# Normalisation sums taken from the projection output, a first stage with sums on 128x4 numbers, and a new VectorE order in gated linear attention

**Profile.** How to read it: one execution, slowest core, us unless ns; L and a number is a source line. 1 busy time by engine, 2 the same in 40 slices (tenths; PEclk the granted TensorE clock), 3 DMA queues, 4 the chain that set the end, 5 groups by cost and what they waited for, 6 DMA issues and landing times.

```text
span 2716.4 us, 35911 instructions
## 1 busy us (share of the span) xinstructions
PE 2622.1 (97%) x12876; PEld 2127.0 (78%) x12876; DVE 1154.7 (43%) x2091; ACT 1001.0 (37%) x1602; POOL 1036.7 (38%) x442
## 2 busy tenths in 40 slices
PE   6999998999999999999999999999999999999998
PEld 4788887777777688888888888888666667888887
DVE  6544226675444214654413644123444456422212
ACT  4222236353444444322333332223554335322221
POOL 0444452233333245344454444452221224444443
PEclk9999998999999899899999999999999999999999
DMA  6555431122222223355532554332111222223232
GB/s 259 204 194 196 132 117 50 55 69 73 86 84 81 81 94 138 106 194 196 186 124 70 178 190 158 101 124 100 47 46 57 84 71 95 84 93 100 93 108 94
DMA packets 78570, 313.31 MB, mean 115 GB/s; under 512 B 9072, under 2 KB 11888, under 8 KB 69008
## 3 DMA queue, kind: packets, MB, share of 16 engines
q1 hardware_dynamic: 65520, 238.22, 26.6%
q10 hardware_dynamic: 12960, 73.86, 7.6%
HBM read 309.91 MB, written 2.13 MB: 115 GB/s over the span
## 4 chain that ended last, share of the span: by engine, by line
PE 84%; DVE 7%; issue 5%; ACT 3%; POOL 0%; DMA 0%; DVEq 0%; ACTq 0%; SPq 0%; POOLq 0%
PE bank L1735 23%; PE bank L1737 23%; PE bank L1736 23%; PE bank L1776 2%; PE bank L1777 2%; PE bank L1778 2%; PE pair L1946 1%; PE pair L2012 1%; PE bank L2022 1%; PE bank L2030 1%; PE bank L2166 1%; DVE h_lo L1170 1%; DVE lev L1395 1%; DVE lev L1394 1%; PE bank L2150 1%
## 5 line engine op out<-in xcount | busy, mean ns | idle before, releaser
L536 POOL TENSOR_TENSOR w_lo<-raw,w_hi 128x1024 fp32r<-128x1024 f32 x414 | 1018.8, 2463 | 1627.4 <-ACT w_hi L580 1566.2
L580 ACT ACTIVATE w_hi<-raw 128x1024 fp32r<-128x1024 f32 x420 | 444.0, 1059 | 1115.7 <-PE bank L1737 1088.9
L1735 PE MATMUL bank<-h_hi,w_hi 128*128 128x512 f32 x2064 | 833.6, 404 | 5.5 <-POOL w_lo L536 4.0
L1737 PE MATMUL bank<-h_hi,w_lo 128*128 128x512 f32 x2064 | 807.5, 391 | 0.0
L1736 PE MATMUL bank<-h_lo,w_hi 128*128 128x512 f32 x2064 | 806.1, 391 | 0.0
L1735 PEld LDWEIGHTS bank<-h_hi,w_hi 128*128 128x128 f32 x2064 | 389.9, 189 | 98.7 <-issue 17.1
L1737 PEld LDWEIGHTS bank<-h_hi,w_lo 128*128 128x128 f32 x2064 | 388.6, 188 | 83.3
L1736 PEld LDWEIGHTS bank<-h_lo,w_hi 128*128 128x128 f32 x2064 | 389.5, 189 | 77.0 <-issue 4.1
L1735 PE MATMUL bank<-act_hi,w_hi 128*128 128x512 f32 x616 | 239.6, 389 | 0.0
L1736 PE MATMUL bank<-act_lo,w_hi 128*128 128x512 f32 x616 | 239.6, 389 | 0.0
L1737 PE MATMUL bank<-act_hi,w_lo 128*128 128x512 f32 x616 | 239.6, 389 | 0.0
(11 more groups left out here) (391 smaller groups left out, 3047.1 us busy)
## 6 DMA issues: line engine op xcount, KB each, us to landing
raw<-slabs_dram SPq DMA_DIRECT2D x420, 512.0 KB, 3.5
adaw<-ada_dram ACTq DMA_DIRECT2D x62, 1024.0 KB, 7.0
ada<-ada_dram SPq DMA_DIRECT2D x8, 1024.0 KB, 20.3
x<-xt_dram SPq DMA_DIRECT2D x4, 512.0 KB, 8.6
adaw<-ada_dram SPq DMA_DIRECT2D x2, 1024.0 KB, 24.4
fneg<-fneg_scratch ACTq DMA_DIRECT2D x4, 512.0 KB, 3.7
sq<-fneg_scratch ACTq DMA_DIRECT2D x4, 512.0 KB, 3.4
w<-w_dram SPq DMA_DIRECT2D x1, 2048.0 KB, 8.0
```

Source lines behind the costliest of these rows:

```text
L536: nc.gpsimd.tensor_tensor(wl[s][:], raw[s][:], wh[s][:], ALU.subtract).then_inc(lo_done, 1)
L580: nc.scalar.activation(wh[s][:], raw[s][:], ACT.Copy).then_inc(hi_done, 1)
L1735: MM(out, wh[s][:, k], a, start=first and j == 0, stop=False)
L1737: ins = MM(out, wl[s][:, k], a, start=False, stop=end and j == len(tiles) - 1)
```

**Starting point.**

| what | value |
|---|---|
| time, median of 3 | 2719.94 us (2714.86 to 2720.46) |
| profiled execution: time, span | 2718.3 us, 2716.4 us |
| TensorE busy | 2622.1 us (97%) |
| VectorE, ScalarE, GpSimd busy | 1154.7, 1001.0, 1036.7 us |
| granted TensorE clock, mean | 0.983 |
| TensorE share of the chain that ended last | 84% |
| TensorE matmuls in a steady 20 us stretch (100 to 120 us) | 90, busy 20.00 us, clock 1.00 |
| 400 to 420 us (first boundary): TensorE busy, clock | 17.84 of 20 us, 0.83 |
| 1080 to 1100 us (second boundary): TensorE busy, clock | 16.64 of 20 us, 0.77 |
| 460 to 480 us (linear attention): TensorE busy, clock | 15.64 of 20 us, 0.91 |

**Computes.**

```python
def rmsnorm(x, g):
    return x * lax.rsqrt(jnp.mean(x * x, axis=-1, keepdims=True) + EPS) * g

def first_block(x, c, ...):
    mods = jax.nn.silu(c) @ w_ada + b_ada             # sh1, sc1, gt1, sh2, ...
    h = rmsnorm(x, g_pre[0]) * (1 + sc1) + sh1
    x = x + 0.5 * gt1 * rmsnorm(swiglu(h, ...), g_post[0])
    h = rmsnorm(x, g_pre[1]) * (1 + sc2) + sh2
    x = x + gt2 * rmsnorm(token_mixer(h, ...), g_post[1])   # gated linear + forgetting attention
    h = rmsnorm(x, g_pre[2]) * (1 + sc3) + sh3
    x = x + 0.5 * gt3 * rmsnorm(swiglu(h, ...), g_post[2])
    return x

def second_block(h, c, ...):                          # no norm on what a branch returns
    u = rmsnorm(h, norm1) * (1 + sc1) + sh1
    h = h + 0.5 * gt1 * swiglu(u, ...)
    h = h + gt2 * mixer(rmsnorm(h, norm2) * (1 + sc2) + sh2, ...)
    h = h + 0.5 * gt3 * swiglu(rmsnorm(h, norm3) * (1 + sc3) + sh3, ...)
    return rmsnorm(h, final_norm)
```

**Change tried.** At the three double boundaries the sum of the new x squared is no longer taken from the new x: with y scaled by one number r per token, sum((x + r y)^2) = sum(x^2) + r sum(2xy) + r^2 sum(y^2). VectorE accumulates sum(y^2), sum of the gained y squared and sum(2xy) while the output tiles appear, TensorE reduces all three in one go, and VectorE and ScalarE work on two numbers per partition and half (`new_sum`). VectorE then updates x and scales it for the next stage in one pass (`norms`); the low part of h moves from VectorE to GpSimd (`h_low`), which no longer adds squares; the third slab of the next stage is interleaved with the first two. In the first stage VectorE adds the squares, TensorE reduces them to 128x4 numbers, and the modulations of a tile are computed between the tiles before; four of the modulation pieces of the first feed-forward network move from its beginning to its end. In linear attention VectorE makes four levels' products, then alternates masked copies and the other levels, and gates a head's output inside the next head.

```diff
 # GpSimd
+            def h_low(p, half):
+                for n in range(KT):
+                    pool.wait_ge(hh_done, done + n + 1)
+                    nc.gpsimd.tensor_tensor(hl[:, n, hc], xr[:, n, hc], hh[:, n, hc], ALU.subtract).then_inc(h_done, 1)
-            pool.wait_ge(ada0_acc, 2 * ADA0)
-            for c in ONCE:
-                low(c)
...
                 if TWO[b]:
-                    sum_squares(b, 0)
+                    h_low(b, 0)
 # ScalarE: split_h, boundary
-                    nc.scalar.activation(hh[:, n, halves(half)], scratch(n), ACT.Identity, bias=...).then_inc(hh_done, 1)
+                    ins = nc.scalar.activation(hh[:, n, hc], xr[:, n, hc] if TWO[p] else scratch(n), ACT.Identity, bias=shift)
+                    if TWO[p]:
+                        ins = nc.scalar.activation(xr[:, n, hc], xr[:, n, hc], ACT.Identity, bias=shift)
+                    ins.then_inc(hh_done, 1)
...
-                    new_squares(b, 0, range(now))
+                    std_new(b, 0)
 # VectorE, boundary
+            def new_sum(b, half):
+                V.tensor_copy(sums[:, 0:4], sums_at(half)[:, 2:6])
+                recip(ev, c0)
+...
+            def norms(b, half, among=None):
+                for pair in range(0, KT, 2):
+                    for n in (pair, pair + 1):
+                        V.tensor_tensor(scratch(n), y[:, n, hc], rows[:, 0:HALF], ALU.mult).then_inc(y_done, 1)
+                    if pair == 0:
+                        recip(ev + 1, 4 + 2 * half)
+                    for n in (pair, pair + 1):
+                        V.tensor_tensor(x[:, n, hc], x[:, n, hc], scratch(n), ALU.add).then_inc(x_done, 1)
+                    if pair == KT - 2 and among:
+                        new_sum(b, 1)
+                    for n in (pair, pair + 1):
+                        V.scalar_tensor_tensor(xr[:, n, hc], x[:, n, hc], pre_a[:, n:n + 1], rows[:, HALF:T], ALU.mult, ALU.mult)\
+                            .then_inc(u_done, 1)
+                    if pair == 2 and among:
+                        among()
 # VectorE, output tiles of a double boundary
+                            V.scalar_tensor_tensor(ST[:], acc[(m + t) % 2][:], post_x[:, t:t + 1], x[:, t], ALU.mult, ALU.mult)
+                            V.tensor_tensor(ssacc[:], ssacc[:], squared(t), ALU.add)
+                            V.scalar_tensor_tensor(yyacc[:], squared(t), post_s[:, t:t + 1], yyacc[:], ALU.mult, ALU.add)
+                            V.tensor_tensor(xyacc[:], xyacc[:], ST[:], ALU.add).then_inc(ssadd, 1)
...
-                    recip(ev, 0)
-                    post(b, m, 0, ev, SC1)
-                    recip(ev + 1, 4)
-                    norm_h(b, 0, ev + 1, SC1, lambda: recip(ev + 2, 2))
-                    post(b, m, 1, ev + 2, ST)
-                    recip(ev + 3, 6)
-                    norm_h(b, 1, ev + 3, ST)
+                    half_sums(b, m, 0)
+                    new_sum(b, 0)
+                    norms(b, 0, lambda: half_sums(b, m, 1))
+                    norms(b, 1)
 # VectorE, linear attention
-                for l, b in enumerate(LEVELS):
-...
-...
+                for l in range(4):
+                    product(l)
+                if i:
+                    gla_gated(m - 6, i - 1)
                 for l in range(len(LEVELS) + 1):
                     V.copy_predicated(adiag[:], ...)
+                    if l + 4 < len(LEVELS):
+                        product(l + 4)
+                    if l == 1 and i:
+                        gla_low(i - 1)
+                    if l == 3:
+                        across()
+                    if l == 4:
+                        values()
 # VectorE, first stage
-            mods(0)
-            low(0)
-            ...
-            for n in range(2, KT):
-                if n == 2:
-                    scaled_x(n)
-                mods(n)
-                if n < KT - 1:
-                    scaled_x(n + 1)
-                h_low(n)
+            for n in range(2, KT):
+                total = V.tensor_tensor(ssacc[:], ssacc[:], y[:, n], ALU.add)
+            mods(0, 0)
+            V.reciprocal(rcol[:, 0:TT], rcol[:, 0:TT]).then_inc(x_std, 1)
+            mods(0, 1)
+            ...
+            for n in range(1, KT - 1):
+                scaled_x(n + 1)
+                mods(n + 1, 0)
+                h_low(n)
+                mods(n + 1, 1)
+                set_pre(n + 1)
 # TensorE, boundary and head
+                if TWO[b]:
+                    pe.wait_ge(half_summed, 2 * (b - 1) + half + 1)
+                    for q, a in enumerate((ssacc, yyacc, xyacc)):
+                        for t in range(2):
+                            ins = MM(sums_at(half)[:, 2 * q + t:2 * q + t + 1], a[:, t0 + P * t:t0 + P * (t + 1)], ones[:, 0:1], start=True, stop=True)
-                if TWO[b]:
-                    sum_new(b, 0)
+                if TWO[b] and per == 1:
                     spread(ev + 1, 4, SC1)
+                if TWO[p]:
+                    in_step(0, 2, {2: lambda: sum_out(p, 1), 5: lambda: spread(ev + 2, 2, ST, 0), 7: lambda: spread(ev + 3, 6, ST)})
+                    rest(3, 0, {})
+                    in_step(1, 2, {})
+                    rest(3, 1, {2: after} if after else {})
 # modulations of the first feed-forward network
-ADA_FIRST = [0, 24, 46, 64]
-ADA_LATE = (22, 23)
+ADA_FIRST = [-4, 24, 46, 64]
+ADA_LATE = (18, 19, 20, 21, 22, 23)
```

More of the change, by code:

```diff
@@ L93 @@
 SQUARES = _counts(PLAIN)
-SSADD = _counts([max(t - 1, 0) for t in PLAIN])
+SSADD = _counts([t if two else max(t - 1, 0) for t, two in zip(PLAIN, TWO)])
 HALVES = _counts([2 * t for t in SPLIT])
@@ L536, in low @@
                 nc.gpsimd.tensor_tensor(wl[s][:], raw[s][:], wh[s][:], ALU.subtract).then_inc(lo_done, 1)
[L538 to L546, removed]
-            pool.wait_ge(ada0_acc, 2 * ADA0)
-            for c in ONCE:
-                low(c)
+            def h_low(p, half):
+                hc, done = halves(half), 16 * p + 8 * half
+                for n in range(KT):
+                    pool.wait_ge(hh_done, done + n + 1)
+                    nc.gpsimd.tensor_tensor(hl[:, n, hc], xr[:, n, hc], hh[:, n, hc], ALU.subtract).then_inc(h_done, 1)
+            pool.wait_ge(lo_done, AHEAD + len(ONCE))
             at = AHEAD + len(ONCE)
@@ L663, in boundary @@
[L663 to L669, removed]
-                    new_squares(b, 0, range(now))
+                    src = bk[:, halves(t - t0)]
+                    act.wait_ge(ssadd, SSADD[b] + t - 1)
+                    nc.scalar.activation(y[:, t, hc], src, ACT.Identity, scale=post_g[:, t:t + 1])
+                    nc.scalar.activation(squared(t, half)[:, hc], src, ACT.Square).then_inc(sqh_done, 1)
@@ L671, in boundary @@
+            def boundary(b, c, m, per, func):
+                out_halves(b, c, m, 0)
+                std(b, 0)
+                if TWO[b]:
+                    std_new(b, 0)
                     if per == 1:
                         out_halves(b, c, m, 1)
-                        new_squares(b, 0, range(now, KT))
-                    std(ev + 1, 4)
+                    split_h(b, 0, range(0, 2))
                     if per > 1:
                         out_halves(b, c, m, 1)
-                    split_h(b, 0, range(0, 3))
@@ L702, in unit @@
                         high(c + 3, n, i)
+                    elif f == 0 and c + 4 == AHEAD + len(ONCE):
+                        high(c + 4)
                     act.wait_ge(acc_free[(m + 1) % 2], lin((m + 1) // 2, n // 2, i))
@@ L713, in unit @@
                         .then_inc(prodhi, 1)
-                    if not n and (f or c + 4 >= AHEAD + len(ONCE)):
+                    if not n and (f or c + 4 > AHEAD + len(ONCE)) and (z or not TWO[stage_of("ffn", f)]):
                         high(c + 4)
@@ L1150, in pre, with norm_h @@
                 chain.link(V.scalar_tensor_tensor(pre_a[:], mod[:, b, 24 * v + 8:24 * v + 16], 1.0, gain, ALU.add, ALU.mult))
-            def norm_h(p, half, ev, rows, among=None):
+            def norm_h(p, half, ev, rows):
                 b, v = PRE_MOD[p]
@@ L1171, in norm_h @@
                                                ALU.add, ALU.subtract).then_inc(h_done, 1)
[L1172 to L1177, removed]
-                dve.wait_ge(rstd_done, ev + 1)
[L1179 to L1185, removed]
+            def new_sum(b, half):
+                ev, c0 = EVENTS[b] + 2 * half, 2 * half
+                dve.wait_ge(s_sum, 2 * (b - 1) + half + 1)
+                dve.wait_ge(std_done, ev + 1)
+                V.tensor_copy(sums[:, 0:4], sums_at(half)[:, 2:6])
+                recip(ev, c0)
+                dve.wait_ge(rcol_done, ev + 1)
+                for t in range(2):
+                    ins = V.tensor_scalar(rcol[:, 4 + c0 + t:5 + c0 + t], sums[:, t:t + 1], rcol[:, c0 + t:c0 + t + 1], sums[:, 2 + t:3 + t],
+                                          ALU.mult, ALU.add)
+                chain.link(ins)
+                for t in range(2):
```

(60 more changed lines are left out.)

292 lines of the change are left out of this document (162 added, 130 removed), and 2 rows, old and new, of the table ADA_RUNS.

**Estimate beforehand.** The prediction took TensorE, busy 97% of the span, to bound the kernel. First stage 8 us, three boundaries 21 us and linear attention 11 us summed to 40 us, giving 2680 us, with 2662 to 2704 us holding 8 times in 10.

**Effect.** New time over old: 0.9834, so faster.

| what | before | after |
|---|---|---|
| time, median | 2718.74 us of 4 runs (2714.86 to 2720.46) | 2672.83 us of 4 runs (2672.45 to 2674.08) |
| ratio, 95% interval | | 0.9834 (0.9817 to 0.9851) |
| TensorE busy in the span | 2622.1 of 2716.4 us | 2594.5 of 2670.7 us |
| mean granted TensorE clock | 0.983 | 0.989 |

What follows compares the result with a forecast made beforehand.

Steps and rivals of the forecast that it cites:

- The pace step: First stage: with modulations a tile ahead, VectorE's 5.05 us a tile comes near 4.1 us, about 1 us on seven tiles.
- the short sums: First stage: the short sums were to give 1 us more, within the 8 us forecast there.
- The mechanism: Boundaries: both roots are made while the old tiles still run, so the first boundary's 4.55 us gap nearly closes.
- The equal size for three: Boundaries: 7 us counted for each of three, 21 us in all.
- the low clock behind it should shorten: First boundary: matmuls behind the gap run at 0.21 us in place of 0.12; this slow stretch was to shorten, unsized.
- The main step: Linear attention: the new order ends most of TensorE's 16.0 us wait for masked copies; 11 us gained, as VectorE's work stays.
- The other side: Boundaries: GpSimd's h_lo and VectorE's four passes hold TensorE longer, 10 us lost at each, about 2731 us; chance of slower 0.06.

**Why the prediction was right in the direction and 7 us short.**

**Main cause.** The kernel became 45.9 us faster (ratio 0.9834, 0.9817 to 0.9851) because in three places the work that TensorE waited for is now done earlier, while TensorE still has matmuls to run. With the three boundaries alone put back as before, the kernel took 2691.76 us, 18.9 us more. With VectorE's old order in linear attention it took 2684.55 us, 11.7 us more. The start gained 13.2 us by the time of the same instruction in both traces; the modulations put back in their tile's own turn cost 4.8 us of them, and three small moves put back together 6.5 us. The single losses of all runs are not to be added up: the later boundaries keep their gain only if ScalarE makes the high part of the next stage's fifth slab early, ahead of the first unit's product, so its loss and that of the boundaries overlap.

**First stage and start: forecast 8 us, came 13.2 us.** The pace step held in part. The forecast was 1 us on each of seven tiles and 1 us from the short sums. A tile took 5.05 us because VectorE's 2.30 us of modulations stood between two of its steps; with a tile's modulations ahead, VectorE's low parts come every 3.90 us (40.83 less 36.93), the chain stays on TensorE from 33.77 us on, and a tile takes TensorE's 4.08 us. The first matmul behind the first stage came 8.1 us earlier (72.23 to 64.11 us), close to the forecast, but partly by luck, as these 8.1 us are made up otherwise.
- The short sums brought the first tile's matmul forward by 2.5 us (26.75 to 24.24 us), but the second tile's came no earlier (33.64 to 33.77 us), as VectorE now has four of the passes for slabs' low parts in between in place of three, and the first half of the third tile's modulations. They gave nothing, in place of 1 us, and the second tile's own step gave nothing either (5.33 us before, 5.84 us after).
- The third to the sixth tile gave the 1 us each that was forecast (5.05 to 4.08 us). The last two gave 4.9 us. The step to the last tile had taken not 5.05 but 7.27 us (59.16 to 66.43 us), because GpSimd's passes for two slabs' low parts ran beside VectorE's last modulations and an operation of VectorE on 128x1 numbers, 0.22 us long elsewhere, took 2.44 us; behind that wait the last tile's first matmuls stood 0.43 us apart in place of 0.23. VectorE's line in the kernel before, then GpSimd's:

```profile
61.43 2.44 DVE L1673 SCALAR_TENSOR_TENSOR small<-mod,small,cols 128x1 f32<-128x1 f32 x1
```

```profile
61.47 4.68 POOL L536 TENSOR_TENSOR w_lo<-raw,w_hi 128x1024 fp32r<-128x1024 f32 x2 [61.02 <-DVE ada L1124]
```

The step that failed is the end of the sum: it stopped with the first stage, and the 5.1 us behind it (13.2 less 8.1) were put at nothing. There TensorE had waited 3.25 us for GpSimd's low part of a slab, behind VectorE's wait of 2.79 us for a piece of modulation:

```profile
86.52 0.50 PE L1735 MATMUL bank<-h_hi,w_hi 128*128 128x512 f32 x1 [3.25 <-POOL w_lo L536]
```

With the two slabs' low parts on GpSimd again, the four pieces back in the first units and the fifth slab's high part late, a wait of 4.36 us for a slab's low part came back and the start was 6.5 us longer. Any one of the three put back alone moved the start by 1.6 us or less: each hides behind the others.

**Boundaries: forecast 7 us each and 21 us in all, came 7.5, 4.9 and 9.3 us, together 21.7 us.** The mechanism was right: both roots are made while the old tiles run, and the gap closed from 4.84 to 0.82 us at the first boundary and from 4.83 to 0.82 us at the third. The forecast misread two rows on the way. The summation that opens the gap at 406.26 us is the boundary's first, not its second. And the 12.0 us of waits for VectorE's low parts are those of the whole run, not of one boundary's two halves: 3.2 us at each of the first two boundaries and 4.5 us at the third. The equal size for three was wrong, in both directions, so that the total came out near the forecast because the misses cancel.
- At the second boundary the gap went only from 6.95 to 4.74 us, as the old tiles end at 1055.73 us and the first low part of the new input releases TensorE at 1060.47 us. The step "the low clock behind it should shorten" failed here: over 40 us the granted clock was 0.77 and 0.89 before and is 0.78 and 0.88 after, while over the first 20 us of the first boundary it rose from 0.83 to 1.00. At the second boundary the sums of two output tiles run among the norms (1061.08 to 1064.81 us, against one tile from 394.89 to 396.43 us at the first boundary), and 19.3 us pass from VectorE's first scaled tiles of one half to those of the other, against 15.4 us at the first. VectorE does not work all that time: for 5.3 us of it (3.6 us at the first boundary) it waits for TensorE to spread the second half's roots, behind matmuls of which many ran at the lower clock (0.50 over 10 us). Fifteen matmuls put into that gap raised the clock from 0.50 to 0.87 in the first 10 us and left the time where it was (2672.4 us): TensorE then waited for VectorE and GpSimd, the clock was 0.79 in the next 10 us, and the spread came no sooner behind the first scaled tiles (15.4 us in both kernels). VectorE and the lower clock hold this boundary by turns; what either is worth alone is not shown.
- At the third boundary TensorE had waited longer for low parts than at the others (4.5 us against 3.2 us), and 0.73 us more for a slab's low part. The gain there hangs on a condition that the prediction does not name, that ScalarE makes the fifth slab's high part early. With it late again, there and at the second boundary, TensorE waited 2.37 us for GpSimd's low part of a slab at each of the two, and the kernel took 2683.52 us, 10.7 us more, 7.8 us of them at these two boundaries by the times of the same instruction in both traces. It is a condition and hardly a gain of its own: with the old boundaries and the high part early, 8.4 of the third boundary's 9.3 us were gone.

**Linear attention: forecast 11 us, came 10.6 us by the traces and 11.7 us by the run with the old order.** The main step held: with masked copies between the products, TensorE's wait for them fell from 16.0 to 2.8 us. The forecast took 5 us off the 16.0 us because VectorE's work stays, without a row for that size. That reason holds in the first head, where VectorE was and is full (19.25 and 19.68 of 20 us busy) and only some 0.3 us were gained. Over the stretch VectorE is busy for 131.51 of 210 us, and a part of the wait came back elsewhere: TensorE's wait ahead of the products with the values rose from 0.9 to 4.3 us, and 2.1 us for ScalarE's copy `vt` are new.

**The other side: 10 us lost at each boundary if GpSimd's low parts held TensorE.** They do hold it, but for 6.5 us in twelve waits over all three boundaries. That is less than the 10.9 us of waits for VectorE's low parts that they replaced, so nothing was lost.

**Sum.** 8 and 21 and 11 were to make 40 us; 13.2, 21.7 and 10.6 make 45.5 of the 45.9 us. The term that was mis-sized is the start, by 5.2 us: it stopped at the end of the stage that was rewritten and did not follow the slabs and pieces into the first units behind it. That the boundaries and the first stage came near their terms was in part luck, as said above.

**What to carry to other kernels.**

Where the busiest engine waits at a boundary between stages, ask which numbers the next stage's first work needs and from what they could be worked out before the last tile is done: a sum of squares of a sum splits into sums that need no new pass. When a stage is rewritten, follow its slower helpers into the first units of the next stage, and put small moves back together as well as one by one: three moves that each showed 1.6 us or less were worth 6.5 us together. Read the granted clock behind each gap by itself, for the same change raised it from 0.83 to 1.00 over 20 us at one boundary and left it at 0.77 to 0.78 at the next. And look at what a busy engine waits for over the whole stretch: 20 us in which VectorE was full spoke for one head of four.

**What the runs showed of the hardware.**

A VectorE operation on a single column took as long as a whole pass of GpSimd. With the two slabs' low parts on GpSimd, VectorE's timeline and then GpSimd's:

```profile
54.00 2.46 DVE L1777 SCALAR_TENSOR_TENSOR small<-mod,small,cols 128x1 f32<-128x1 f32 x1
```

```profile
54.05 4.76 POOL L544 TENSOR_TENSOR w_lo<-raw,w_hi 128x1024 fp32r<-128x1024 f32 x2 [53.60 <-DVE ada L1141]
```

The same operation takes 0.22 us where GpSimd is idle (50.51 us in the changed kernel); here it lasts as long as the first of GpSimd's two passes (2.40 us). TensorE did not wait for it there, as the modulations are a tile ahead; in the kernel before, the same operation took 2.44 us beside GpSimd's passes, and the step to the last tile 7.27 us in place of 5.05. In the same way a modulation of 128x1024 numbers took 3.36 us in place of 1.22 us beside GpSimd's low parts in the kernel before (84.19 us). The Trainium skill, page "SBUF — State Buffer", section "Who interferes with whom", says that a VectorE instruction with two inputs in SBUF contends with a GpSimd instruction that reads SBUF. These traces agree, with 2.46 against 0.22 us and 3.36 against 1.22 us.

At the second boundary the granted clock was 0.50 (the lower of its two levels, 1.2 GHz) in the 10 us behind a gap of 4.74 us, and 0.87 in the same 10 us with fifteen wide matmuls put into that gap; the time did not change. The Trainium skill, page "TensorE: Matmul & The Clock Gate", section "What's actually happening", calls the throttled state the default, which activity releases. The two windows agree with it, 0.50 against 0.87.
